# Attention softmax kept in the PSUM bank of the scores instead of in SBUF

### Which function is being tuned?

```python
s = einsum('qd,kd->qk', q, k) * scale          # 256 x 256
s = where(mask, s, -inf)                       # causal, window or dilated
m = max(s, axis=-1)                            # with a sink: max(m, sink)
e = exp(s - m)
p = e / (sum(e, axis=-1) + exp(sink - m))      # the sink's term where there is one
o = einsum('qk,kd->qd', p, v)
y = o * sigmoid(gate)                          # gate = hn @ w_gate, then y @ w_out
```

### Which lines change?

The scaled and masked scores overwrite the raw ones in their PSUM bank, the exponential is done in place there, and the normalisation reads PSUM and writes `sm` in SBUF, which TensorE turns as before. For a head with a sink the two maxima go to two columns of the bank that its masked scores don't use, instead of to `small` in SBUF. The wait for the turning of the couple before, which frees `sm`, moves from the scaling to the normalisation.

```diff
 # exps (ScalarE)
-                        probs = sm[:, i, qt, 0:keys(hd, qt)]
+                        probs = ps[:, 4 + i, qt * T:qt * T + keys(hd, qt)]
                         ins = af(probs, probs, ACT.Exp, bias=s4[:, qt:qt + 1],
                                  accum_out=s4[:, 2 + qt:3 + qt])
 # softmax_in (VectorE)
-                    if a + i >= 2:
-                        dve.wait_ge(at_turned, a + i - 1)
-                    top, negate = (s4[:, 0:2], True) if hd["sink"] is None else (s4[:, 6:8], False)
+                    top, negate = (s4[:, 0:2], True) if hd["sink"] is None else (ps[:, 4 + i, P:P + 2], False)
                     if hd["mask"] is None:
-                        step(ts(sm[:, i, :, :].rearrange("p a b -> p (a b)"), ps[:, 4 + i, :], hd["scale"], None, MUL))
-                        ins = nc.vector.tensor_reduce(top, sm[:, i, :, :], AX, MAX, negate=negate)
+                        step(ts(ps[:, 4 + i, :], ps[:, 4 + i, :], hd["scale"], None, MUL))
+                        ins = nc.vector.tensor_reduce(top, spare(4 + i), AX, MAX, negate=negate)
                     else:
                         for qt in range(2):
                             n = keys(hd, qt)
-                            step.post(stt(sm[:, i, qt, 0:n], ps[:, 4 + i, qt * T:qt * T + n], hd["scale"],
-                                          masks[:, hd["mask"], qt, 0:n], MUL, ADD))
+                            of = ps[:, 4 + i, qt * T:qt * T + n]
+                            step.post(stt(of, of, hd["scale"], masks[:, hd["mask"], qt, 0:n], MUL, ADD))
                         step.wait()
                         for qt in range(2):
-                            ins = nc.vector.tensor_reduce(top[:, qt:qt + 1], sm[:, i, qt, 0:keys(hd, qt)], AX, MAX,
+                            ins = nc.vector.tensor_reduce(top[:, qt:qt + 1],
+                                                          ps[:, 4 + i, qt * T:qt * T + keys(hd, qt)], AX, MAX,
                                                           negate=negate)
...
-                        ts(s4[:, 0:2], s4[:, 6:8], col("sinks", 1, hd["sink"]), -1.0, MAX, MUL).then_inc(at_neg, 1)
+                        ts(s4[:, 0:2], top, col("sinks", 1, hd["sink"]), -1.0, MAX, MUL).then_inc(at_neg, 1)
 # softmax_out (VectorE)
+                    if a + i >= 2:
+                        dve.wait_ge(at_turned, a + i - 1)
                     if hd["mask"] is None:
-                        ins = tt(sm[:, i, :, :], sm[:, i, :, :], wide(s4[:, 2:4], 2), MUL)
+                        ins = tt(sm[:, i, :, :], spare(4 + i), wide(s4[:, 2:4], 2), MUL)
                     else:
                         for qt in range(2):
-                            probs = sm[:, i, qt, 0:keys(hd, qt)]
-                            ins = ts(probs, probs, s4[:, 2 + qt:3 + qt], None, MUL)
+                            n = keys(hd, qt)
+                            ins = ts(sm[:, i, qt, 0:n], ps[:, 4 + i, qt * T:qt * T + n], s4[:, 2 + qt:3 + qt], None, MUL)
```

### Where does the old version spend its time?

The page is one execution under the profiler, slowest core; times in us unless marked ns, Lnnn a source line. Parts: engine busy times, 40 slices in busy tenths (PEclk is TensorE's granted clock), DMA queues, the critical chain, the costliest instruction groups (busy, mean ns, idle before and its releaser), DMA issues.

```text
span 2199.4 us, 38273 instructions
## 1 busy us (share of the span) xinstructions
PE 2141.1 (97%) x12182; PEld 1854.5 (84%) x12182; DVE 1090.9 (50%) x1879; ACT 1259.9 (57%) x2263; POOL 1763.9 (80%) x1401
## 2 busy tenths in 40 slices
PE   8999999999999999999999999999999999989997
PEld 7887878888888888888888888888888888877886
DVE  6456676345572145532455554425634642387612
ACT  6475456566555466765666465446655544466654
POOL 7789687999898877789898768776799877655796
PEclk9999999999999999999999999999999999999999
DMA  8565434666666654456666545654566666533464
GB/s 263 184 182 169 131 109 141 190 185 188 186 195 210 178 165 147 148 172 186 183 198 201 151 146 172 185 183 144 144 203 187 207 191 185 173 115 117 140 185 147
DMA packets 211680, 378.72 MB, mean 172 GB/s; under 512 B 23633, under 2 KB 34257, under 8 KB 211409
## 3 DMA queue, kind: packets, MB, share of 16 engines
q1 hardware_dynamic: 207360, 369.39, 55.7%
q10 hardware_dynamic: 4176, 7.53, 1.0%
HBM read 374.73 MB, written 2.10 MB: 171 GB/s over the span
## 4 chain that ended last, share of the span: by engine, by line
PE 67%; POOL 17%; issue 7%; DVE 6%; ACT 2%; POOLq 0%; DVEq 0%; ACTq 0%
PE ps L517 40%; PE ps L518 20%; POOL w_lo L438 17%; PE ps L769 1%; PE ps L791 1%; PE ps L636 1%; DVE sm L2208 1%; PE ps L781 1%; ACT w_hi L870 0%; DVE ps L1518 0%; PE ps L547 0%; DVE tb L1517 0%; POOLq L437 0%; PE ps L591 0%; PE ps L504 0%
## 5 line engine op out<-in xcount | busy, mean ns | idle before, releaser
L438 POOL TENSOR_TENSOR w_lo<-raw,w_hi 128x512 fp32r<-128x512 f32 (+1 forms) x1386 | 1749.1, 1279 | 418.4 <-ACT w_hi L870 361.0
L870 ACT ACTIVATE w_hi<-raw 128x512 fp32r<-128x512 f32 (+1 forms) x1420 | 866.9, 619 | 760.2 <-PE ps L518 680.5
L517 PE MATMUL ps<-xa,w_hi 128*128 128x512 f32 x2832 | 1011.3, 401 | 14.8 <-DVE xa L1566 8.3
L518 PE MATMUL ps<-xa,w_lo 128*128 128x256 f32 x2832 | 796.3, 281 | 0.0
L517 PE MATMUL ps<-xb,w_hi 128*128 128x512 f32 x2160 | 764.2, 399 | 3.1 <-DVE ob L1872 1.8
L517 PEld LDWEIGHTS ps<-xa,w_hi 128*128 128x128 f32 x2832 | 534.9, 189 | 147.5 <-issue 11.7
L518 PE MATMUL ps<-xb,w_lo 128*128 128x256 f32 x2160 | 604.4, 280 | 0.0
L518 PEld LDWEIGHTS ps<-xa,w_lo 128*128 128x128 f32 x2832 | 538.2, 190 | 0.5
L517 PEld LDWEIGHTS ps<-xb,w_hi 128*128 128x128 f32 x2160 | 406.7, 188 | 100.2 <-DVE ob L1872 2.0
L518 PEld LDWEIGHTS ps<-xb,w_lo 128*128 128x128 f32 x2160 | 408.2, 189 | 0.6
L1517 DVE TENSOR_SCALAR tb<-ps 128x512 f32<-128x512 f32 x110 | 75.7, 689 | 335.5 <-PE ps L518 334.6
(11 more groups left out here) (345 smaller groups left out, 1997.2 us busy)
## 6 DMA issues: line engine op xcount, KB each, us to landing
raw<-w_gate_dram SPq DMA_DIRECT2D x128, 256.0 KB, 3.0
raw<-w_ogz_dram SPq DMA_DIRECT2D x128, 256.0 KB, 3.0
raw<-w_odin_dram SPq DMA_DIRECT2D x128, 256.0 KB, 3.0
raw<-w_evmoba_dram SPq DMA_DIRECT2D x112, 256.0 KB, 3.0
raw<-w_ein_dram SPq DMA_DIRECT2D x96, 256.0 KB, 3.1
raw<-w_evout_dram SPq DMA_DIRECT2D x80, 256.0 KB, 3.0
raw<-w_odgate_dram SPq DMA_DIRECT2D x72, 256.0 KB, 2.9
raw<-w_einz_dram SPq DMA_DIRECT2D x64, 256.0 KB, 3.0
```

The source lines that it names most:

```text
L438: nc.gpsimd.tensor_tensor(w_lo[:, slot, 0:n], raw[:, at, 0:n], w_hi[:, slot, 0:n].bitcast(F32), SUB).then_inc(lo_pool, 1)
L517: mm(ps[:, bank + b, :], w_hi[:, slot, at], x[:, x0 + k, :], start=(k == 0), stop=False)
L518: ins = mm(ps[:, bank + b, 0:T], w_lo[:, slot, at], x[:, x0 + k, 0:T], start=False, stop=(k == st.blocks - 1))
L870: af(w_hi[:, slot, 0:n], raw[:, at, 0:n], ACT.Copy).then_inc(act_rounded, 1)
```

### How fast was the old version?

| | |
|---|---|
| time, median of 3 runs | 2196.22 us (2194.73 to 2198.04) |
| time of the profiled execution | 2201.18 us |
| its span | 2199.4 us |
| TensorE matmul busy | 2141.1 us (97%) |
| VectorE busy | 1090.9 us (50%) |
| ScalarE busy | 1259.9 us (57%) |
| GpSimd busy | 1763.9 us (80%) |
| mean granted TensorE clock | 0.992 |
| the chain that ended last | TensorE 67%, GpSimd 17%, issue 7%, VectorE 6%, ScalarE 2% |

### Faster or slower?

About level: a run takes 0.23% less time than it did.

| | before | after |
|---|---|---|
| time, median | 2198.3 us (20 runs, 2191.56 to 2203.07) | 2193.14 us (20 runs, 2187.87 to 2195.74) |
| ratio to before, 95% interval | | 0.9977 [0.9969, 0.9985] |
| span of the profiled execution | 2199.4 us | 2191.1 us |

The change makes the kernel 5.2 us faster, 0.23%. The forecast was 10 us, with a range that ended at 2193.0 us.

The account below looks back on a forecast made before the run. TensorE, 97% busy, was taken to bound the kernel. From 2196.2 us, 7.6 us of waiting and 2.4 us of clock come off, giving 2186.2 us, 8 times in 10 between 2182.5 and 2193.

Parts of the forecast that it names:

- what the stall is and where it acts: Third softmax stage only: VectorE's SBUF-to-SBUF normalisation stands still while GpSimd holds something both need; TensorE waits 9.6 us, six times.
- no cost of PSUM: Softmax on VectorE and ScalarE: the in-place writes and the maxima read from PSUM cost no more than before.
- the pair behind the stall: Third stage: two normalisations reading PSUM take 0.28 + 0.42 = 0.7 us instead of 2.4, saving 1.7 of 2.08 us.
- the term of the wait: Third stage: TensorE's 9.6 us wait for the normalisation falls to some 2 us, a gain of 7.6 us.
- The term of the clock: Third stage: granted clock averages 0.97, losing 4.9 us; shorter gaps bring half back, 2.4 us.

### Why was the prediction half right?

**The main cause.** The kernel became 5.2 us faster because the normalisation of the softmax no longer reads SBUF. Two kernels show it from both sides. With only the exponential's destination and the normalisation's source moved to PSUM, the old kernel took 2191.78 us, 0.9970 of its time. With only these two put back to SBUF, the changed kernel took 2198.38 us, against 2198.41 us for the kernel before. What the normalisation waited for is GpSimd: with GpSimd's subtractions cut from 512 to 32 columns (about 1280 to 255 ns each) in the gate product of the third attention stage, the old softmax had no normalisation over 367 ns, where the longest had been 1410 ns, and the kernel took 2187.84 us. The Trainium skill, page "SBUF — State Buffer", section "SBUF: two separate sides", states a rule for this: VectorE and GpSimd share one pair of ports, and whichever starts first, a GpSimd operation or one of VectorE in a two-port mode or with two SBUF inputs (the latter only against a GpSimd operation that reads SBUF), has it for its whole instruction, while the other waits. The traces agree: a normalisation of 128 columns from SBUF that began 0.24 us behind a subtraction took 1.12 us instead of 0.29 us, and an addition of two SBUF inputs that began 0.14 us behind one took 1.16 us instead of 0.16 us.

**Right: what the stall is and where it acts.** The forecast read the long normalisations as VectorE standing still while GpSimd holds something that both need, and the short subtractions show that. It put the whole effect into the third attention stage, as TensorE waited for the normalisation nowhere else. All of these waits lay there, before and after, and the stage went from 154.0 to 146.0 us in the two profiled executions.

**Right but for one part: no cost of PSUM.** The forecast said that scores, maxima and exponentials in PSUM cost no more than before. The masking and the reduction take some 10 ns more, the exponential 56 ns less (median 437 against 493 ns). The normalisation's median rose from 347 to 414 ns. With short subtractions on GpSimd it took 287 ns from SBUF at 128 columns and 352 ns at 256 (means); from PSUM, after the change, it took 351 and 476 ns, so 128 more columns cost 65 ns from SBUF and 125 ns from PSUM. The Trainium skill, page "VectorE: DVE Perf Modes", section "Why PSUM operands drop a tier", says that an operand in PSUM rules out the two-port mode at fp32; the 65 against 125 ns agree. A pair of normalisations that is not held is so 0.19 us longer (0.74 against 0.55 us). The forecast set the pair behind the stall at 0.7 us, which is near, but did not follow the 0.19 us that the couple's first pair gains.

**Wrong: the term of the wait, 7.6 us forecast.** The step that failed is that the stall would go when the normalisation no longer took part in it, leaving 0.3 to 0.4 us at each of six waits, some 2 us. TensorE's wait fell only from 9.6 to 6.3 us, that is by 3.3 us. The stall moved two instructions up VectorE's queue, into the addition of the sink's exponential: two columns plus two columns, both from SBUF. In the timeline before, it started 0.15 us ahead of a subtraction of GpSimd; after, 0.14 us behind one, as the first pair of normalisations ahead of it had become 0.19 us longer. It takes 0.16 us when free and was held four times to about 1.17 us, up to the end of that subtraction; three of the four left TensorE waiting 1.4 to 1.5 us. With that one operand moved to PSUM as well no addition took over 158 ns, TensorE's wait fell by another 3.2 us to 3.1 us, and the kernel took 2188.53 us, 0.9947 of before, 9.9 us less. That is the gain which the forecast had given to the change alone, and 6.5 us of wait gone where it had 7.6. The trace before could have warned of it: the maximum's 128x2 operation, also from SBUF to SBUF, was held to 810 ns there, so the question had to be asked of every short operation on the chain, and not only of the one in which the wait happened to fall.

**The term of the clock, 2.4 us forecast: about right, by an estimate.** Half of what the clock lost in the stage was to come back. In the trace after, it is 1.00 over the whole stage, against 0.97 before, which by the forecast's own sum is 4.9 us. One trace is not a steady gain: with the normalisation alone moved the clock was still 0.98 in the stage, with waits of TensorE up to 1.6 us long, while after the change they go up to 1.5 us. In the profiled execution of the kernel with the sink's exponential in PSUM (waits up to 0.5 us) and in that with the short subtractions (up to 0.4 us) it was 1.00. The mean clock that is on record for every execution tells more: 0.99535 in the 20 of the changed kernel, 0.99405 in 22 of the kernel before. That is 2193 x 0.00465 = 10.2 us lost against 2198 x 0.00595 = 13.1 us, so by this estimate some 3 of the 5.2 us are clock, and little over 2 us are the shorter waits. Why the clock loses less is not isolated by any run; that shorter waits of TensorE bring it is what the six traces suggest, one trace to a kernel.

**The number.** The forecast counted from a median of three runs, 2196.2 us; over 20 runs the kernel before takes 2198.3 us. So 2.1 of the 6.9 us between 2186.2 and 2193.14 us come from the starting point, and the other 4.8 us from the gain, which was half of what was forecast.

### What carries over to other kernels?

Look for an operation of VectorE that is now and then several times its median, and whose end falls on the end of a GpSimd instruction. Moving its SBUF input, or one of two, to PSUM freed it here. But the stall belongs to the chain and not to the operation: list every VectorE operation between the wait and its consumer that reads SBUF twice or goes from SBUF to SBUF, two-column ones too, look in the trace which kinds are held, and move those, or the next one takes the stall over. One that is free today may only come first by chance: here 0.15 us decided. The change brought 5.2 us, one more two-column operand some 4.7 us besides.

### What did the runs show that I had not expected?

- A two-column operation can cost as much as a big one: in the changed kernel the addition of 128x2 from SBUF took 151 ns at least and 1174 ns at most, the 128x2 scaling of the maximum up to 1199 ns with its source in SBUF (the kernel with the normalisation alone moved) and no more than 222 ns with it in PSUM (16 executions each).
- The reciprocal, from SBUF to SBUF, was not held: 165 to 168 ns in all 26 executions, among them one at 1960.72 us that ran inside a subtraction of GpSimd. Nor was the reduction that reads SBUF: 286 to 411 ns in 44 executions of the kernel before.
- Over both sizes (30 of 256 columns, 22 of 128), an exponential that reads SBUF and writes PSUM had a median of 458 ns, with PSUM to SBUF 464 ns, with PSUM to PSUM 437 ns, and 493 ns with both in SBUF.
